# A hybrid backbone on eight cores: state buffers, diagonals by DMA and a fourth matmul tap

## What was changed

The last head gets two more state buffers, laid over the diagonals' memory, for its third and fourth pair of tiles. The diagonals are no longer made by ScalarE but come ready from HBM, one load per head on GpSimd's queue, converted from float32 to bfloat16 on the way. In the last two of a layer's 22 feed-forward chunks one tap moves from VectorE to TensorE.

```diff
-        self.dcwT_d = di("dcwT", [128, 120])
+        self.dn_diag = di("dn_diag", [8, 128, 15 * 128])
...
+        o_dg = off
         self.g_DG, = many(1, [15, 128], BF16)
+        self.g_SFL = [cv(o_dg + 256 * i, [2, 128])[0] for i in range(2)]
...
+    def g_state(self, h, i):
+
+        slot = i // 2
+        return self.g_SFL[slot - 2] if h == HEADS - 1 and slot >= 2 else self.g_SFA[slot % 2]
...
 def ffn_pe_taps(c):
 
-    return [(dr, 1) for dr in range(3)] + ([(1, 0)] if c < 8 else [])
+    return [(dr, 1) for dr in range(3)] + ([(1, 0)] if c < 8 or c >= NCH - 2 else [])
...
         for n, (j, tt) in enumerate(G_PROJ):
-            t0, t1 = TILES[tt]
-            for m in range(2 * n, min(2 * n + 2, 15)):
-                w = (m // 5) * 40 + h * 5 + m % 5
-                dg = act.activation(M.g_DG[:, m, :], M.ident, AF.Copy, scale=M.dcwT[:, w:w + 1])
-            if n == 7:
-                dg.then_inc(*S("g_dg").inc(h))
+        for j, tt in G_PROJ:
             act.wait_ge(*S("g_proj_ps").at(h, j, tt))
...
-                sf = two(M.g_SFA[(i // 2) % 2])
+                sf = two(M.g_state(h, i))
...
-            new, old = M.g_SFA[slot % 2], M.g_SFI if i == 0 else M.g_SFA[((i - 1) // 2) % 2]
+            new, old = M.g_state(h, i), M.g_SFI if i == 0 else M.g_state(h, i - 1)
             dve.wait_ge(*S("g_e_ps").at(h, i))
-            if i % 2 == 0 and (slot >= 2 or h > 0):
+            if i % 2 == 0 and slot >= 2 and h == HEADS - 1:
+                dve.wait_ge(*S("g_conv_ps").at(h, 2, 1))
+            elif i % 2 == 0 and (slot >= 2 or h > 0):
                 dve.wait_ge(*(S("g_nsd%d" % (slot % 2)).at(h, slot - 2) if slot >= 2 else S("g_nsd%d" % slot).at(h - 1, slot + 2)))
...
+    def gdnI(l, it):
+
+        if it == 0:
+            pool.wait_ge(*S("g_cpz").at())
+        elif it < HEADS:
+            pool.wait_ge(*S("g_conv_ps").at(it - 1, 2, 1))
+        if it < HEADS:
+            pool.dma_start(out=M.g_DG.rearrange("p m n -> p (m n)"), in_=M.dn_diag[it]).then_inc(*S("g_dg").inc(it, by=16))
...
-            sp.dma_start(out=M.nsd[slot, h], in_=M.g_SFA[slot % 2]).then_inc(*S("g_nsd%d" % (slot % 2)).inc(h, slot, by=16))
+            sp.dma_start(out=M.nsd[slot, h], in_=M.g_state(h, 2 * slot)).then_inc(*S("g_nsd%d" % (slot % 2)).inc(h, slot, by=16))
```

More of the change, by code:

```diff
@@ L421, in __init__ @@
         self.ml_normT = sb("ml_normT_s", [128, 1])
-        self.dcwT = sb("dcwT_s", [128, 120])
         self.lmask = sb("lmask_s", [128, 7, 128], BF16)
@@ L1451, in g_A @@
             act.wait_ge(*S("g_conv_ps").at(h - 1, 2, 1))
-        for n, (j, tt) in enumerate(G_PROJ):
-            t0, t1 = TILES[tt]
-            for m in range(2 * n, min(2 * n + 2, 15)):
-                w = (m // 5) * 40 + h * 5 + m % 5
-                dg = act.activation(M.g_DG[:, m, :], M.ident, AF.Copy, scale=M.dcwT[:, w:w + 1])
-            if n == 7:
-                dg.then_inc(*S("g_dg").inc(h))
+        for j, tt in G_PROJ:
             act.wait_ge(*S("g_proj_ps").at(h, j, tt))
@@ L2319, in fnet1 @@
         pool.dma_start(out=M.lmask[:].rearrange("p a b -> p (a b)"), in_=M.lmask_d).then_inc(*S("ld_pool").inc(by=16))
-    stages = dict(fnet1=fnet1)
+    def gdnI(l, it):
[5 more added lines that the diff above has]
+            pool.dma_start(out=M.g_DG.rearrange("p m n -> p (m n)"), in_=M.dn_diag[it]).then_inc(*S("g_dg").inc(it, by=16))
+    stages = dict(fnet1=fnet1, gdnI=gdnI)
     load_fnet(0)
@@ L2384, in sp_program @@
                                     (M.cbT, M.cbT_d), (M.mpar, M.mpar_d), (M.msel, M.msel_d), (M.ml_normT, M.ml_normT_d),
-                                    (M.dcwT, M.dcwT_d), (M.gpar, M.gpar_d), (M.keep, M.keep_d), (M.selcol, M.selcol_d))):
+                                    (M.gpar, M.gpar_d), (M.keep, M.keep_d), (M.selcol, M.selcol_d))):
         sp.dma_start(out=dst[:], in_=src).then_inc(*S("ld_sp").inc(i, by=16))
@@ L2501, in _prep @@
     shared["dn_wg"] = wg.reshape(1024, 192)
-    shared["dcwT"] = np.ascontiguousarray(np.moveaxis(_fm(f("dn_conv_w")[0]), 1, 2)).reshape(128, 120)
+    taps5 = _fm(f("dn_conv_w")[0])
+    dia = np.zeros((8, 128, 15, 128), np.float32)
+    row = np.arange(128)
+    for j in range(3):
+        for tap in range(5):
+            dia[:, row, j * 5 + tap, row] = taps5[:, tap, j * 8:j * 8 + 8].T
+    shared["dn_diag"] = dia.reshape(8, 128, 1920)
     gp = np.zeros((4, 32, 2), np.float32)
```

## The program it belongs to

```python
def gated_delta_mix(h, ...):                 # layer 1 only, 8 heads of 128
    qkv, z, gates = split(h @ w_in)
    qkv = silu(dwconv_seq(qkv, conv_w))      # 5 taps along the sequence, per channel
    ...
    o_f, s_f = gdn_chunked(q, k, v, g[:, :, 0], beta[:, :, 0], s0[:, 0])
    o_b, s_b = gdn_chunked(<reversed>, s0[:, 1])
    o = rmsnorm(o_f + o_b[:, ::-1], norm_g) * silu(z)
    return o @ w_out, stack([s_f, s_b])      # the final states are outputs

def step(s, xs):                             # scan over chunks, inside gdn_chunked
    v_new = u_n - w_n @ s
    o_n = qd_n @ s + qk_n @ v_new
    s = s * exp(gl_n) + kd_n.T @ v_new
    return s, o_n

def conv_ffn(h, w_up, conv_w, conv_b, w_down, rows):
    a, g = split(h @ w_up)                   # 2816 channels each
    g = dwconv_grid(g, conv_w) + conv_b      # 3x3 depthwise: 9 taps
    return (silu(g) * a) @ w_down
```

## Baseline

| what | value |
|---|---|
| median of 3 runs | 2609.08 us (2607.29 to 2768.21) |
| profiled execution, its own time | 2605.99 us |
| its span on the slowest core | 2604.4 us |
| PE, PEld, DVE, ACT busy in the span | 2151.8, 1116.0, 1669.0, 1172.7 us |
| POOL busy | 119.2 us |
| DMA | 174.72 MB, mean 67 GB/s |
| chain that ended last, by engine | PE 68%, DVE 12%, ACT 8%, issue 7%, DMA 4% |
| making the diagonals (L1456, ACT), 120 instructions | 42.8 us |
| load of a head's weights, 1024 KB, issue to landing (median) | 10.2 us |

### One profiled run, no edit

The page is one execution under the profiler, slowest core; times in us unless marked ns, Lnnn a source line. Parts: engine busy times, 40 slices in busy tenths (PEclk is TensorE's granted clock), DMA queues, the critical chain, the costliest instruction groups (busy, mean ns, idle before and its releaser), DMA issues.

```text
span 2604.4 us, 41920 instructions; the slowest of 8 cores (2589.8 to 2604.4 us)
## 1 busy us (share of the span) xinstructions
PE 2151.8 (83%) x14072; PEld 1116.0 (43%) x14072; DVE 1669.0 (64%) x2463; ACT 1172.7 (45%) x2563; POOL 119.2 (5%) x185
## 2 busy tenths in 40 slices
PE   1999999777677777666899978779589997989997
PEld 0644443334444444344344434444334443834443
DVE  0227887556666666575788775545578876058886
ACT  2435332645555545453633253765663325254322
POOL 1010000000000000000000000000000000000000
PEclk9999999978888888876999996888799999999999
DMA  9996433233313331423533213534453335312321
GB/s 184 135 147 93 74 65 51 38 46 51 58 28 56 46 53 26 71 42 67 94 62 65 51 33 52 86 61 82 80 91 61 65 61 87 66 31 40 72 45 65
DMA packets 100700, 174.72 MB, mean 67 GB/s; under 512 B 7312, under 2 KB 80016, under 8 KB 93840
## 3 DMA queue, kind: packets, MB, share of 16 engines
q0 software_dynamic: 82288, 154.35, 36.7%
q1 hardware_dynamic: 18208, 17.68, 2.4%
HBM read 315.86 MB, written 10.50 MB: 125 GB/s over the span
## 4 chain that ended last, share of the span: by engine, by line
PE 68%; DVE 12%; ACT 8%; issue 7%; DMA 4%; DVEq 0%; POOL 0%; ACTq 0%; POOLq 0%; SPq 0%
PE ps L780 12%; PE ps L797 11%; PE ps L839 8%; PE ps L814 5%; PE ps L918 4%; PE ps L744 4%; PE ps L1202 4%; PE ps L856 3%; PE ps L764 2%; DVE scr L1967 2%; DMA scr<-w_ada 2%; PE ps L947 2%; PE ps L725 1%; PE ps L1000 1%; PE ps L1014 1%
## 5 line engine op out<-in xcount | busy, mean ns | idle before, releaser
L1789 DVE SCALAR_TENSOR_TENSOR scr<-scr,cwT_s 128x1024 f32<-128x1024 bf16 x408 | 523.8, 1284 | 34.9 <-DVE scr L1789 1.4
L1382 ACT ACTIVATE scr<-scr,cbT_s 128x1024 f32<-128x1024 f32 x88 | 101.2, 1150 | 391.3 <-DVE scr L1789 391.3
L1708 DVE SCALAR_TENSOR_TENSOR X<-ps,MOD,X 128x512 f32<-128x512 f32 x160 | 118.5, 748 | 184.2 <-PE ps L765 106.5
L1401 ACT CAST scr<-ps 128x512 bf16<-128x512 f32 x176 | 103.1, 588 | 238.9 <-PE ps L797 238.9
L797 PE MATMUL ps<-H,slot 128*128 128x512 bf16 x736 | 171.1, 386 | 13.0 <-ACT H L1343 13.0
L780 PE MATMUL ps<-H,slot 128*128 128x512 bf16 x736 | 171.5, 387 | 9.2 <-DVE scr L1775 9.2
L1359 ACT ACTIVATE scr<-X 128x512 bf16<-128x512 f32 x144 | 89.5, 627 | 172.3 <-DVE X L1708 128.1
L918 PE MATMUL ps<-H,slot 128*128 128x512 bf16 x512 | 150.2, 448 | 13.6 <-DMA slot<-dn_wh 6.1
L780 PE MATMUL ps<-H,scr 128*128 128x512 bf16 x672 | 154.8, 384 | 3.3 <-DVE scr L1775 3.3
L797 PE MATMUL ps<-H,scr 128*128 128x512 bf16 x672 | 153.7, 382 | 3.6 <-ACT H L1343 3.6
L814 PE MATMUL ps<-scr 128*128 128x512 bf16 x592 | 145.7, 384 | 6.3 <-ACT scr L1406 6.3
(11 more groups left out here) (321 smaller groups left out, 3687.4 us busy)
## 6 DMA issues: line engine op xcount, KB each, us to landing
slot<-w_ada POOLq DMA_DIRECT2D x38, 1024.0 KB, 11.7
slot<-w_up POOLq DMA_DIRECT2D x23, 1024.0 KB, 9.4
scr<-w_up POOLq DMA_DIRECT2D x21, 1024.0 KB, 12.6
scr<-w_down POOLq DMA_DIRECT2D x24, 448.0 KB, 6.9
scr<-w_ada POOLq DMA_DIRECT2D x10, 1024.0 KB, 21.4
slot<-dn_wh POOLq DMA_DIRECT2D x8, 1024.0 KB, 10.2
slot<-ml_wh POOLq DMA_DIRECT2D x8, 896.0 KB, 8.9
slot<-tab POOLq DMA_DIRECT2D x5, 1024.0 KB, 12.6
```

What stands on the lines that cost most here:

```text
L1708: return dve.scalar_tensor_tensor(M.X[:, oc, t0:t1], p[:], gate[:, oc:oc + 1], M.X[:, oc, t0:t1], ALU.mult, ALU.add)
L1789: dve.scalar_tensor_tensor(acc, gp[:, dr:dr + 16, dc:dc + 64], M.cwT[:, w:w + 1], base, ALU.mult, ALU.add).then_inc(*S("ffn_tap").inc(l, c ...
```

## Measured

The edit hardly moved the run time (+0.22%).

The kernel with the change takes 2612.53 us against 2606.14 us before (medians of 16 runs each); the ratio is 1.0022 with a 95% interval of 1.0012 to 1.0031, 5.7 us slower (3.1 to 8.1).

The account below looks back on a forecast made before the run. The prediction held that the relieved engine nowhere sets the pace for long, with TensorE full in the last feed-forward chunks. 4.0 - 2.0 - 5.4 = -3.4 us gave 2605.7 us; further relief made it 2605 us, range 2594 to 2612.

Parts of the forecast that it names:

- VectorE's tap buys nothing in the last two chunks: Last two feed-forward chunks: TensorE is kept full by projections, VectorE idles 3.87 us before its update, so its tap ends nothing.
- The two matmuls cost TensorE 0.5 us per chunk, 4.0 us in all: Last two feed-forward chunks, four layers: two more matmuls on TensorE's path, 0.5 us in each of eight chunks, +4.0 us.
- Nothing else happens in the feed-forward: Feed-forward: the sum held only the +4.0 us of added matmuls there, with no term for TensorE's clock.
- ScalarE's diagonals in the chain of waits give 5.4 us: DeltaNet: the chain of waits passes one pair of ScalarE's diagonals per head, 0.68 us each, 5.4 us less for eight heads.
- The further relief expected behind ScalarE's shorter queue: Behind ScalarE's shorter queue: some more relief, taking the forecast from 2605.7 to 2605 us.
- The state buffers give 2.0 us: Last DeltaNet head: the state update's wait for a store goes, VectorE idle 3.38 against 1.35 us, about 2.0 us less.
- The diagonals' load delays nothing: DeltaNet: about 1 MB per head, needed only after eight projections; a weight load of that size landed in 10.2 us.
- the way to 2680 us: DeltaNet: diagonals' load goes ahead of weight loads, seven later heads each wait 10.2 us, about 2680 us; given little chance.

## Looking back

### Why the prediction was wrong

The prediction was 2605 us, 4 us faster than the single set of times known then; the kernel became 5.7 us slower (3.1 to 8.1). The main cause is the fourth tap on TensorE. Alone it made the kernel 0.29% slower (interval -0.01% to 0.58%), with the mean span of the cores 11.2 us longer. The two DeltaNet parts without it measured 0.16% faster (0.60% faster to 0.29% slower), with the mean span under 0.5 us longer, which is within the noise. Two steps of the prediction failed: it took 5.4 us off for ScalarE's diagonals, of which about 1 us showed, and it put what the tap does to TensorE's clock at nothing.

- *VectorE's tap buys nothing in the last two chunks.* Right. With that tap left out altogether and nothing added to TensorE, the shortest feed-forward (from its first up projection to the start of its tail) stayed at 249.96 us (249.93 before). VectorE idles 3.87 us before its update, and its last gate is done 3 to 5 us before TensorE reads it. The reason given, that TensorE is full there, is not exact: it waits 1.54 us and 2.67 us on VectorE, which had itself been waiting for TensorE.
- *The two matmuls cost TensorE 0.5 us per chunk, 4.0 us in all.* The mechanism was right and the term nearly so: the shortest feed-forward grew by 0.87 us, 3.5 us for four. With the tap in six chunks it grew by 2.58 us, three times as much.
- *Nothing else happens in the feed-forward.* This step failed, by omission. Ahead of the last value projection TensorE waits 2.67 us, and in some feed-forwards the granted clock is then down to 0.50 for part of it: the 16 matmuls take 4.9 to 5.3 us instead of 3.6. Before, that happened in 8 of 32 feed-forwards (eight cores, four layers), after the change in 17, with the tap alone in 28. The four feed-forwards grew by 5.6 us with the change and by 7.9 us with the tap alone; the matmuls account for 3.5 to 3.7 us of that, and the added low ones, at 1.7 us each, for 1.9 and 4.2 us as a mean over the cores. More matmuls or a longer wait do not explain the counts: with the tap in six chunks only 7 of 32 met the lower clock, at the same wait. What decides is where the projection starts against the times at which the clock record changes level, which lie on one even grid per core: all 97 low ones of 256 in eight kernels start between 1.34 us ahead of such a time and 0.68 us behind it, and none of the 159 others does. In the first feed-forward the tap in two chunks puts all 16 cores of two kernels into that stretch (17 of 40 without it), and the tap in six chunks puts all eight past it. What sets the position in the later layers is not shown. The Trainium skill ("TensorE: Matmul & The Clock Gate", Part 1) says that the number of slow matmuls at a kernel's start differs between runs of one kernel; no run here shows that count, but in mid-kernel the cores of a single run differ too (4 of 8 low in the first feed-forward of the kernel before).
- *ScalarE's diagonals in the chain of waits give 5.4 us.* This is the term that failed most. With the diagonals loaded and nothing else changed, DeltaNet took 739.8 us, inside the 737.4 to 741.5 us of the kernels without that load. Only the first head's step, with one head under way, got 1.1 us shorter. At the pairs of diagonals followed in three later heads ScalarE's 0.68 us had been tied with VectorE's own queue: at two the stretch around it was 3.86 us with and without the diagonals, and at the third it fell by 0.1 us only. A chain shows the last of several arrivals, not how far behind the second one is. The further relief expected behind ScalarE's shorter queue does not show either.
- *The state buffers give 2.0 us.* Right: the stretch to the last head's end fell from 134.1 us or more to 132.2 us with the buffers alone. Taking the difference of the two idle times (3.38 and 1.35 us) and not the 6.95 us that the chain booked on the store was the better reading.
- *The diagonals' load delays nothing.* Right: no wait on it in the trace, though it lands after 19.3 us, nearly twice the 10.2 us that was taken from the weight loads. The one wait on a head's weights is 5.5 us (6.1 before), so the way to 2680 us did not open.

With these measured terms the sum is +5.6 us for the feed-forwards and -3.3 us for DeltaNet, +2.3 us. The rest of the 5.7 us is not settled. mLSTM, untouched, took 366.2 us after and 363.0 us before, and 367.7 us with the tap alone. There it spent 9.8 us more at the lower clock; at half speed that can cost up to 4.9 us, an estimate that covers the 4.7 us measured. The 3.2 us of mLSTM after the change would nearly close the sum, but it lay between 363.9 and 365.6 us in the other kernels, and one execution of each is too few to say that the tap does it.

### What to carry to other kernels

Before moving work off an engine, look whether that engine or its receiver ends last in that very stretch: where the giver's idle gap ends on the receiver's own work, as here, the move costs its full price. An entry in the chain of waits was an upper bound here: 5.4 us of diagonals were worth about 1 us and 6.95 us on a store about 2 us. What an entry is worth is the gap to the second-latest arrival, and the cheap way to see that is to follow the other engine's queue over the same stretch. For changes of a few microseconds, time each stage on every core over several profiled kernels: here two traces alone gave 6.6 us of gain in DeltaNet, of which 3.3 us is left against the mean of the four kernels with the old code.

### What the runs showed of the hardware

The same wait of 2.67 us ahead of the same 16 matmuls left TensorE at 2.4 GHz in some feed-forwards and at 1.2 GHz for part of them in others, 1.7 us apart, and the share moved between 6 and 28 of 32 from kernel to kernel. The granted clock changed level only at times on one even grid per core, and the place of the projection's start on that grid separated the two cases in all 256 feed-forwards. In the first feed-forward the tap in two chunks, 0.87 us more of matmuls ahead of that start, brought all eight cores of both kernels that have it to the lower clock; without it 17 of 40 cores had it there. With work left out of VectorE and TensorE's work unchanged the count was 14, against 6 to 9 in the four other kernels without the tap, and that kernel took 0.13% longer (0.04% to 0.22%). A load that converts float32 to bfloat16 into 480 KB landed after 19.3 us (median; 5.7 to 24.2), while the 1024 KB loads of the heads' weights on the same queue landed after 11.7 us; whether the conversion, the packets or the queue ahead of it made the difference was not tried.
